# A two-layer trunk on eight cores: latent keys ahead of the gate, gate chunks interleaved with query chunks, norm sums by constant selectors

**Trace summary.** One profiled execution on the slowest core, in us unless ns is written; L12 is line 12 of the kernel. 1 busy time (PEld: TensorE's weight loads), 2 busy tenths in 40 slices (PEclk: granted clock), 3 DMA queues, 4 the chain that ended last, 5 costly groups with the idle time before them and its releaser, 6 DMA issues.

```text
span 715.7 us, 9216 instructions; the slowest of 8 cores (704.4 to 715.7 us)
## 1 busy us (share of the span) xinstructions
PE 652.3 (91%) x3526; PEld 502.4 (70%) x3526; DVE 386.4 (54%) x612; ACT 303.4 (42%) x563; POOL 244.8 (34%) x208
## 2 busy tenths in 40 slices
PE   0799978899998999788998998988999999999997
PEld 0799878788887997566876877788997333345532
DVE  5677785737168762448559468553663032563012
ACT  5267467622246543345355354444663021333010
POOL 6159972515064526307226054013443010100000
PEclk9999989999988559999999999999999999999999
DMA  6878758523223222110120210669779998999995
GB/s 182 238 246 240 240 182 245 172 92 114 89 88 92 88 86 60 59 32 29 36 82 1 60 59 1 218 199 318 229 213 296 358 296 258 311 340 323 333 333 209
DMA packets 35212, 126.04 MB, mean 176 GB/s; under 512 B 3936, under 2 KB 4192, under 8 KB 35168
## 3 DMA queue, kind: packets, MB, share of 16 engines
q1 hardware_dynamic: 35168, 125.45, 54.9%
HBM read 124.91 MB, written 0.52 MB: 175 GB/s over the span
## 4 chain that ended last, share of the span: by engine, by line
PE 67%; DVE 13%; POOL 6%; ACT 5%; issue 4%; DMA 4%; SPq 0%; DVEq 0%; POOLq 0%; ACTq 0%
PE bank L1548 13%; PE bank L1867 11%; PE bank L1570 7%; PE bank L1572 7%; PE bank L1571 7%; PE bank L1552 6%; PE bank L1852 4%; DVE low_a L1041 3%; PE bank L1856 2%; DVE mx L1262 2%; PE bank L1913 2%; DVE xq L1042 2%; POOL red L538 1%; DMA raw_a<-in_wo 1%; ACT high_a L679 1%
## 5 line engine op out<-in xcount | busy, mean ns | idle before, releaser
L1041 DVE TENSOR_TENSOR low_a<-raw_a,high_a 128x1024 fp32r<-128x1024 f32 x100 | 148.6, 1505 | 45.0 <-ACT high_a L679 44.6
L679 ACT ACTIVATE high_a<-raw_a 128x1024 fp32r<-128x1024 f32 x110 | 114.2, 1054 | 48.4 <-DMA raw_a<-in_wo 26.2
L1548 PE MATMUL bank<-xq,high_a 128*128 128x384 f32 x320 | 98.3, 375 | 31.1 <-DVE low_a L1041 29.8
L1548 PEld LDWEIGHTS bank<-xq,high_a 128*128 128x128 f32 x320 | 62.4, 197 | 32.8 <-DVE low_a L1041 22.4
L1552 PE MATMUL bank<-xq,low_a 128*128 128x192 f32 x320 | 79.7, 259 | 0.0
L1548 PE MATMUL bank<-qn,high_a 128*128 128x384 f32 x256 | 75.9, 366 | 2.1 <-POOL low_a L602 2.1
L1552 PEld LDWEIGHTS bank<-xq,low_a 128*128 128x128 f32 x320 | 63.7, 200 | 0.0
L1552 PE MATMUL bank<-qn,low_a 128*128 128x192 f32 x256 | 62.8, 255 | 1.0 <-DVE qn L1041 1.0
L1570 PE MATMUL bank<-high_a,c_hi 128*128 128x512 f32 x128 | 52.2, 408 | 3.5 <-DVE kr_l L1041 2.2
L1572 PE MATMUL bank<-high_a,c_lo 128*128 128x512 f32 x128 | 51.2, 400 | 0.0
L1571 PE MATMUL bank<-low_a,c_hi 128*128 128x512 f32 x128 | 50.9, 398 | 0.0
(11 more groups left out here) (276 smaller groups left out, 1337.2 us busy)
## 6 DMA issues: line engine op xcount, KB each, us to landing
raw_c<-in_bin SPq DMA_DIRECT2D x34, 512.0 KB, 8.3
raw_a<-in_gate SPq DMA_DIRECT2D x32, 512.0 KB, 5.0
raw_a<-in_wo SPq DMA_DIRECT2D x32, 512.0 KB, 4.9
raw_b<-in_bin SPq DMA_DIRECT2D x30, 512.0 KB, 10.0
raw_c<-in_wob SPq DMA_DIRECT2D x20, 512.0 KB, 15.0
raw_a<-in_qup SPq DMA_DIRECT2D x12, 512.0 KB, 3.5
raw_b<-in_wob SPq DMA_DIRECT2D x12, 512.0 KB, 17.7
raw_a<-in_ckv SPq DMA_DIRECT2D x10, 512.0 KB, 4.3
```

The lines of the kernel that those rows point to most:

```text
L679: return nc.scalar.activation(dst, src, ACT.Copy)
L1041: return nc.vector.tensor_tensor(dst, src, high.bitcast(F32), ALU.subtract)
L1548: return nc.tensor.matmul(dst[:, 0:2 * WIN], w_hi[:, cols], acts[:, k, :], start=first, stop=last)
```

**Timings so far.**

| what | value |
|---|---|
| time, median of 3 | 718.89 us (717.7 to 723.11) |
| profiled execution, its own time | 717.49 us |
| its span, core 6 | 715.7 us |
| PE busy | 652.3 us (91%) |
| DVE busy | 386.4 us (54%) |
| ACT busy | 303.4 us (42%) |
| POOL busy | 244.8 us (34%) |
| moved by DMA | 126.04 MB, mean 176 GB/s |

**Reference program.**

```python
def mla_mixer(h, cos, sin, w_in, g_qa, w_q_up, g_kva, w_kv_up, g_qn, g_kn, w_o):
    proj = h @ w_in                      # 2048 -> 512 + 512 + 64 + 2048
    c_q, c_kv, k_rope, gate = jnp.split(proj, [512, 1024, 1088], axis=-1)
    q = (rms_norm(c_q, g_qa) @ w_q_up).reshape(B, S, 16, 192)
    kv = (rms_norm(c_kv, g_kva) @ w_kv_up).reshape(B, S, 16, 256)
    k_nope, v = jnp.split(kv, [128], axis=-1)
    k = jnp.concatenate([k_nope, jnp.broadcast_to(k_rope[:, :, None, :], (B, S, 16, 64))], axis=-1)
    q = rms_norm(q, g_qn)
    k = rms_norm(k, g_kn)
    ...
    o = dense_causal_attention(q, k, v).reshape(B, S, 2048)
    return (o * jax.nn.silu(gate)) @ w_o
...
x = x + mla_mixer(rms_norm(x, a_norm), ...)
k_band, v_band = shared_kv(x, ...)
x = x + swa_mixer(rms_norm(x, b_norm), k_band, v_band, ...)
```

**Change tried.** The latent keys (xk, ckv) come right behind the query latent; in their first chunk each row block waits only for its own xk unit. The 16 gate chunks follow, and behind 12 of them stand two query chunks each (none behind chunks 0, 1, 5 and 9). Gate chunks use banks 0 and 1, query chunks banks 2 and 3. The squares of the keys' input get a ring of four buffers, and GpSimd's rotary angles come behind all of these squares. GpSimd takes every fourth low part of the gate and query units. The sum over each query head's squares is one matmul of 192 columns, accumulated in one bank with a constant selector as the weights, instead of two matmuls of one or two columns with the squares as the weights; the sums are then transposed. The sums of the latents' squares are taken chunk by chunk.

```diff
-C_IDENT, C_PERM, C_ONES, C_COS, C_SIN, C_STACK, C_HALF, C_INV, C_END = 0, 128, 256, 384, 512, 640, 704, 706, 708
+C_IDENT, C_PERM, C_ONES, C_COS, C_SIN, C_STACK, C_INV, C_HEAD, C_PAIR, C_END = (
+    0, 128, 256, 384, 512, 640, 704, 706, 850, 994)
...
-XK_UNITS, XK_CH = 8, 2
+XK_UNITS, XK_CH, XK_RING = 8, 2, 4
...
+def queries_after(j):
+    u = j - 2 - (j > 5) - (j > 9)
+    return range(0) if j in (0, 1, 5, 9) else range(2 * u, 2 * u + 2)
...
         add("xq", 2)
         add("cq", 2 * KL - 1)
-        for j in range(A_HEADS):
+        add("xk", XK_UNITS // 2)
+        add("ckv", 1)
+        add("xk", XK_UNITS // 2)
+        add("ckv", 2 * KL + 1)
+        for j in range(KD):
             add("gate", 2)
-            if j % 2 == 0:
-                add("xk", 1)
-        add("ckv", 2 * KL + 2)
-        add("qup", Q_CHUNKS // 2)
+            if queries_after(j):
+                add("qup", 1)
...
-        self.pool_low = [name == "qup" and r % 3 == 0
+        self.pool_low = [self.start["gate"][4] <= r < self.start["kup"][0] and r % 4 == 3
...
+        sq_xk, end = place(at_t, ("sq_xk", [P, XK_RING - 1, UW], F32))
+        sq_c, ckv, end = place(at_t, ("sq_c", [P, 2, S], F32), ("ckv", [P, KL, S], F32))
+        assert end <= at_t + 4 * KD * WIN
...
-        N_CQ, N_GATE, N_CKV, N_KR = 0, KL, KL + KD, 2 * KL + KD
-        N_QUP = N_KR + 1
-        N_WO = N_QUP + Q_CHUNKS
+        N_CQ, N_CKV, N_KR = 0, KL, 2 * KL
+        gates_at, queries_at = [], []
+        for j in range(KD):
+            gates_at.append(N_KR + 1 + len(gates_at) + len(queries_at))
+            for i in queries_after(j):
+                queries_at.append(N_KR + 1 + len(gates_at) + len(queries_at))
+        N_WO = N_KR + 1 + KD + Q_CHUNKS
...
+            if n in gates_at:
+                return bank[(gates_at.index(n) + 1) % 2]
+            if n in queries_at:
+                return bank[3 - queries_at.index(n) % 2]
             return bank[n % 2]
...
+            for i in range(XK_UNITS // 2):
+                input_squares(i)
+            for j in range(KL):
+                pool.wait_ge(s_pd, N_CQ + j + 1)
+                nc.gpsimd.tensor_tensor(cq_sq[:, j, :], cq_raw[:, j, :], cq_raw[:, j, :],
+                                        ALU.mult).then_inc(s_cqsq, 1)
+            input_squares(XK_UNITS // 2)
+            factors(0, HT, 2)
+            for i in range(XK_UNITS // 2 + 1, XK_UNITS):
+                input_squares(i)
             pool.wait_ge(s_pos, 16)
             pool.wait_ge(s_cst, 16)
             link(nc.gpsimd.tensor_copy(pos_f[:, :], pos_i[:, :]))
             link(nc.gpsimd.tensor_scalar(angle[:, :], pos_f[:, :], cst[:, C_INV:C_INV + 1], 1.0, ALU.mult, ALU.mult))
-            factors(0, HT, 2)
-            input_squares(0)
+            factors(1, HT, 2)
             whole_turns(0.0)
-            input_squares(1)
-            factors(1, HT, 2)
+            factors(2, P, TT)
             within_pi(0.0, sines)
-            input_squares(2)
             whole_turns(0.25)
-            input_squares(3)
             within_pi(0.25, cosines)
...
+            def latents_low(k):
+                pool.wait_ge(s_ch, k + 1)
+                nc.gpsimd.tensor_tensor(c_lo[:, k, :], ckv[:, k, :], c_hi[:, k, :].bitcast(F32),
+                                        ALU.subtract).then_inc(s_cl, 1)
+            def query_squares(i):
+                pool.wait_ge(s_pd, queries_at[i] + 1)
                 if i >= Q_RING:
                     pool.wait_ge(s_qs, i + 1 - Q_RING)
                 v = q_raw[:, i % Q_RING, :]
                 nc.gpsimd.tensor_tensor(q_sq[:, i % Q_RING, :], v, v, ALU.mult).then_inc(s_qsq, 1)
-                if 10 <= i < KL + 10:
-                    k = i - 10
-                    pool.wait_ge(s_ch, k + 1)
-                    nc.gpsimd.tensor_tensor(c_lo[:, k, :], ckv[:, k, :], c_hi[:, k, :].bitcast(F32),
-                                            ALU.subtract).then_inc(s_cl, 1)
+            for j in range(KD):
+                splits(end_gate(j))
+                if j == 2:
+                    pool.wait_ge(s_tab, TAB_PARTS)
+                    nc.gpsimd.tensor_tensor(kr_sq[0:ROPE, :], kr0[0:ROPE, :], kr0[0:ROPE, :],
+                                            ALU.mult).then_inc(s_krsq, 1)
+                if j in (2, 3):
+                    latents_low(2 * j - 4)
+                    latents_low(2 * j - 3)
+                if j == 8:
+                    gate_scale(0)
+                if j == 10:
+                    gate_silu(0)
+                for i in queries_after(j):
+                    splits(end_qup(i))
+                    query_squares(i)
+            gate_scale(1)
+            gate_silu(1)
...
-                        act.wait_ge(s_acc, XQ_UNITS - 1 + i)
-                        square(sq_x[:, 0:ch * w], raw(r, ch * w)).then_inc(s_sqx, 1)
+                        if i >= XK_RING - 1:
+                            act.wait_ge(s_acc, XQ_UNITS + i - XK_RING)
+                        square(squares_xk(i), raw(r, ch * w)).then_inc(s_sqk, 1)
...
+            for j in range(KL):
+                splits(end_ckv(j))
+                out_ready(N_CKV + j)
+                if j == 0:
                     act.wait_ge(s_cst, 16)
                     act.wait_ge(s_masks, 16)
                     copy(ident_bf[:, :], ident)
                     copy(mask_a[:, :, :], masks_f[:, 0:2 * S].rearrange("p (t s) -> p t s", t=2))
                     copy(mask_b[:, :], masks_f[:, 2 * S:2 * S + WIN]).then_inc(s_mask, 1)
...
+                    act.wait_ge(s_acc, XQ_UNITS - 1 + XK_RING + 1)
+                if j >= 2:
+                    act.wait_ge(s_sum, 2 + j)
+                square(sq_c[:, j % 2, :], bank[(N_CKV + j) % 2][:, :]).then_inc(s_sqc, 1)
+                if j == 3:
+                    act.wait_ge(s_cqn, 1)
+                    copy(cq[:, :, 0:WIN], cq_raw[:, :, :]).then_inc(s_cqh, 1)
+            splits(end_ckv(KL))
+            out_ready(N_KR)
+            copy(kr_raw[:, :], bank[N_KR % 2][:, :]).then_inc(s_pa, 1)
+            act.wait_ge(s_pd, N_KR + 1)
+            copy(krg[:, :], kr0[:, :], gains[:, G_KR:G_KR + 1]).then_inc(s_krg, 1)
+            def table_sines():
+                for n, v in enumerate((sines, cosines)):
+                    act.wait_ge(s_red, n + 1)
+                    nc.scalar.activation(v[:, :], v[:, :], ACT.Sin).then_inc(s_sin, 1)
+            def tables_out():
+                act.wait_ge(s_spr, 2 * TAB_PARTS)
+                for q in range(TAB_PARTS):
+                    copy(sin_t[:, q * TW:(q + 1) * TW], bank[4 + q][:, 0:TW])
+                    copy(cos_t[:, q * TW:(q + 1) * TW], bank[4 + q][:, TW:2 * TW]).then_inc(s_tab, 1)
...
+            for j in range(KD):
+                splits(end_gate(j))
+                second_half(gates_at[j])
+                if j == 0:
+                    table_sines()
+                if j == 1:
+                    tables_out()
+                if j in (1, 2):
+                    latents_high(2 * j - 2)
+                    latents_high(2 * j - 1)
+                if j == 9:
+                    gate_tanh(0)
+                for i in queries_after(j):
+                    splits(end_qup(i))
+                    second_half(queries_at[i])
+                    if i:
+                        queries_gained(i - 1)
+                    if i == 5:
+                        act.wait_ge(s_krt, 1)
+                        copy(kr_tok[:, :, :], bank[7][:, :].rearrange("p (t d) -> p t d", t=TT)).then_inc(s_krtok, 1)
+                    if i >= 4 and i % 3 == 1:
+                        head_pair_rotated(i // 3 - 1)
             queries_gained(Q_CHUNKS - 1)
             head_pair_rotated(PAIRS_A - 1)
+            gate_tanh(1)
...
+            def latents_out(j):
                 dve.wait_ge(s_sqc, j + 1)
+                dve.wait_ge(s_acc, XQ_UNITS - 1 + (XK_RING + 2 if j < 2 else XK_RING + 3))
                 nc.vector.tensor_copy(ckv[:, j, :], bank[(N_CKV + j) % 2][:, :]).then_inc(s_pd, 1)
-                if j == 1:
-                    dve.wait_ge(s_sum, 3)
-                    link(nc.vector.tensor_scalar(mean_k[:, :], bank[4][:, 0:TT], 1.0 / D, EPS, ALU.mult, ALU.add))
-                    nc.vector.tensor_copy(factor[:, 2, :], mean_k[:, :]).then_inc(s_mean, 1)
-                    link(nc.vector.tensor_scalar(mean_k[:, :], mean_k[:, :], EPS, None, ALU.mult))
-                if j == 2:
-                    spread(2, P, TT)
+            splits(end_ckv(0))
+            input_mean()
+            latents_out(0)
+            query_mean()
+            spread(0, HT, 2)
+            splits(end_ckv(1))
+            latents_out(1)
+            key_mean()
+            dve.wait_ge(s_spread, 1)
+            nc.vector.tensor_copy(r_q[:, :], bank[2][:, 0:WIN]).then_inc(s_rq, 1)
+            spread(1, HT, 2)
+            splits(end_ckv(2))
+            latents_out(2)
+            queries_scaled()
+            spread(2, P, TT)
+            splits(end_ckv(3))
```

(167 more changed lines are left out.)

159 lines of the change are left out of this document (30 added, 129 removed).

**Outcome.** Run time went down by 1.2%.

The changed kernel takes 710.9 us (median of 4 runs, 710.24 to 726.55) against 719.18 us (717.7 to 723.11) for the kernel before in the same runs: a ratio of 0.988, 95% interval 0.984 to 0.992. That is 8 us less where 37 had been forecast. The profiled execution took 711.11 us, with a span of 709.3 us on core 7. In some executions the four cores of one die run at a lower clock and take longer: ratios, and the medians of the experiments, leave these executions out, and on one chip, where one die stayed slower throughout, the four cores of the other die are compared.

The account below looks back on a forecast made before the run. TensorE was taken to set the pace, held up by waits and a half clock. Latents to 108 us, then 68 and 34, gave 210; 17 for waits put key products at 227 instead of 264: 682 us, 8 in 10 between 664 and 702.

Parts of the forecast that it names:

- 29.8 us of waits for low parts in the gate stage: Gate stage of the kernel before: TensorE waits 29.8 us, 20.3 at once, as VectorE stands behind GpSimd's angles and input squares.
- 4.3 us for a gate chunk: Query latent and gate: 115.2 us less 29.8 for 20 chunks, 4.3 us each; sixteen gate chunks cost 68 us.
- gate and query chunks together in 102 us of work: Mixed stage after the latents: 68 us for sixteen gate chunks, some 34 for 96 query products with sums and swaps.
- 17 for waits anywhere: 17 us added for GpSimd's late angles holding up the first gate chunks and for nearly fully used ScalarE, VectorE and DMA.
- The half clock that the prediction feared for this stage: Mixed stage: first gate chunks' waits bring half clock through half of it, costing 51 us: 733 us; slower had chance 0.07.
- the half clock of the query stage costs 15 us: Query up-projection, 197.2 to 264.2 us before: TensorE fully busy at clock 0.50 for 30 us, about 15 us lost.
- the latents in 66 us, from 42 to 108: Latent chunks after the query latent: the first waits for loads until 63 us, four more at 11.3 us reach 108.
- by its bytes alone, 21 us: First latent chunk: waits for 8 input and 2 weight units, 5.2 MB at 252 GB/s, 21 us, exposing some 10 us.
- what follows keeps its length: From the key products on: they begin at 227 instead of 264 us and the rest stays as long, 37 us saved.

**Why the prediction had the side right and the size wrong.**

The main cause of the outcome: on the slowest core the new order wins 34.6 us in query latent, gate and query chunks and gives back 27.9: 22.9 in the latent chunks (latent keys and rotary key), whose input is now prepared in the open, and 5.0 in keys and attention. TensorE's stages, with its idle time in them:

| stage, us on the slowest core | before | idle | forecast | after | idle |
|---|---|---|---|---|---|
| query latent, gate and query chunks | 182.6 | 16.0 | 141 | 148.0 | 8.0 |
| latent chunks | 61.3 | 0.0 | 66 | 84.2 | 14.9 |
| keys and attention, up to the output products | 200.0 | 17.6 | 200 | 205.0 | 20.4 |

What stays is 6.4 us of the span (715.7 to 709.3) and 8 us in the medians. The forecast missed by some 30 us, and the step that failed by most is the length of the latents: 18 us (4 below). Seven more lie in the first row, five in the last.

1. *Step: 29.8 us of waits for low parts in the gate stage, 20.3 of them at once, behind GpSimd's chain of angles and squares.* This was misread. The 20.3 us were the time from the start to the first matmul, which started at exactly 20.3 us; only 9.5 us of these waits lay in the stage. The stand behind GpSimd's squares was real, but it cost TensorE 4.0 us, at 94.8 us of the kernel before:

```profile
94.82 0.66 PE L1548 MATMUL bank<-xq,high_a 128*128 128x384 f32 x1 [4.03 <-DVE low_a L1041]
```

The forecast took the start-up off a stretch of 115.2 us that it lay outside of, and so came to 4.3 us for a gate chunk. At full clock a pair of matmuls takes 0.29 us, a chunk of 16 pairs 4.6 us, as the timeline of the changed kernel in its mixed stage (gate and query chunks) shows (start, length):

```profile
196.06 0.36 PE L1608 MATMUL bank<-xq,high_a 128*128 128x384 f32 x1
...
196.35 0.37 PE L1608 MATMUL bank<-xq,high_a 128*128 128x384 f32 x1
...
196.64 0.36 PE L1608 MATMUL bank<-xq,high_a 128*128 128x384 f32 x1
```

That the error cost only some 7 us in 20 chunks is luck: with only the 9.5 us taken off, the stretch gives 5.3 us a chunk, further from 4.6 than 4.3 is, since it holds norm sums and other waits too.

2. *Step: gate and query chunks together in 102 us of work, plus 17 for waits anywhere, above all at the first gate chunks.* They took 124: TensorE was busy 117 of them, at a clock of 1.00 nearly throughout, and idle 7, of which 1.6 us at the first gate chunks. So the stage is bound by TensorE and not by waits. The work was under-priced by 15 us, some 6 in the 16 gate chunks (4.6 for 4.3 us each) and the rest in the query products with the sums, swaps and rotary work beside them; the waits were over-priced by 10. That the sum came within 5 us is luck too. The half clock that the prediction feared for this stage did not come there; it came in the latents.

3. *Step: the half clock of the query stage costs 15 us.* The fall of the clock was real; in the old order its price was less. A core of the kernel before that ran that stretch at 0.87 needed 59.8 us, two at about 0.50 needed 67.0. With the selector sums (one matmul of 192 columns for each query chunk) alone put into the old order, the slowest core went to 0.88 and all cores took 59.4 to 60.4 us, 0.993 of the time: VectorE was then busy 25.1 of 28 us and, as far as its busy share tells, became the limit. What the new order adds is work for TensorE while VectorE does the queries: in the mixed stage VectorE is busy 103 of 124 us and TensorE 117. With the old narrow sums (two matmuls of one or two columns each) kept in the new order the clock was 1.00 as well (but for one stretch of one core at 0.88), and the kernel was 2.8 us slower than the whole change (706.0 against 703.2 us, 712.0 before, mean of the four cores of one die). So of the 8.8 us there, 6.0 come with the order and 2.8 with the sums added to it. In the Trainium skill, the page "TensorE: Matmul & The Clock Gate" (What's actually happening) says that activity releases the throttle; here one core was busy, by the profile, for 30 us (230 to 260) at 0.50 and was not released. Where the narrow sums were replaced, or gate chunks stood between them, no core stayed at 0.50 there; but another core of the same execution ran at 0.87 with the same narrow sums, so they alone do not hold the clock down.

4. *Step: the latents in 66 us, from 42 to 108.* They took 84 on the slowest core. TensorE stood 9.1 us before the first chunk, 2.1 inside it and 3.8 in the second, and the clock was 0.77 and 0.86 in the two stretches with these waits; the other 8 us of the growth are longer busy time. The forecast priced the keys' input by its bytes alone, 21 us, as if loading were the only work on it. By estimate from the trace ScalarE (2.17 us for each of 8 units) needs some 17 us as well, and VectorE, at 1.6 us for each of 16 low parts, up to 25. VectorE was busy without a pause from 41.3 to 62.8 us, and the waits of 9.1 and 2.1 us each ended with a low part of a weight unit that stood in its queue behind low parts of this input. With loads, squares and low parts of the keys' input cut to a few columns the latents took 68.8 us on average over the eight cores, where the changed kernel takes 77.6 and the kernel before 60.4, and the kernel took 0.973 of the time before. So 9 of the 17 us are the input. With GpSimd's additions of squares put ahead of its other work and then cut to 16 of 512 columns the kernel took 3.8 us less than with whole ones (715.3 against 719.0), and VectorE's low parts, 1.6 us each while GpSimd adds, took 0.7. The Trainium skill says the same on the page "SBUF — State Buffer" (Who interferes with whom): a VectorE instruction with two SBUF inputs contends with a GpSimd instruction that reads SBUF; the trace agrees (1.6 against 0.7 us). Putting whole additions ahead of GpSimd's other work only moved the wait: the 3.8 us for the sums went, and the wait for the second weight unit grew from 2.1 to 5.3 us on the slowest cores.

5. *Step: what follows keeps its length.* It lost 5 us. Of these 2.9 are a wait for the query norms in the first group of keys, 3.4 to 4.9 with the old sums in the new order; the kernel before had none there. The other 2 us are busy time of TensorE (184.7 against 182.4 us, at a clock of 0.97 against 0.98).

What stays open: with the key input nearly free the latents still took 8 us more than before (68.8 against 60.4, mean of eight cores): 3.4 us of waits and 5 of longer busy time. Norm sums that had stood between gate chunks now stand there too, and the clock was 0.91 to 0.97 over the stage; neither was tried by itself.

**What to carry to other kernels.**

Before a wait is counted as a gain, look at when it happened: a wait list that covers time 0 holds the start-up. Price a low clock by a core that ran the same stretch at a higher one, not by doubling the speed, since the next engine may be the limit. Compare a forecast with the result term by term: here two errors of one stage nearly cancelled, and only the split into work and waits showed them. And when an input is moved ahead of the work that hid it, sum each engine's time on it, with the slowdown that two engines working at once show, not just its bytes.

**What the runs showed of the hardware.**

- Narrow sums (one or two columns, every chunk) went along with a clock held at 0.50 for 30 us on the slowest core while TensorE was busy without a gap; with one sum of 192 columns in their place the same stretch ran at 0.88 on the slowest core of another chip. Between gate chunks the narrow sums did no harm (1.00 on three of four cores, 0.88 at worst on the fourth). With the same narrow sums another core of the first execution ran at 0.87, so the sums alone do not settle the clock.
- Eight cores of one execution differed in this: clocks of 0.87, 0.74 and about 0.50 in the same stretch on cores 0, 3 and 5 or 6.
- A VectorE subtraction of 512 columns with two SBUF inputs took 1.6 us while GpSimd added and 0.7 us otherwise; one of 1024 columns 2.28 against 1.22 us.
